# Two experts gathered at a time, results scattered as token rows, a shorter routing chain, and scan decays spread from diagonals built on ScalarE

### Which function is being tuned?

```python
def ssd_scan(x, dt, a_coef, bm, cm, init):          # run once forward, once on flipped tokens
    a_cum = jnp.cumsum(a, axis=-1)                  # a: (batch, chunk of 128 tokens, group, head, token)
    lmat = jnp.exp(jnp.where(causal, a_cum[..., :, None] - a_cum[..., None, :], -jnp.inf))
    cb = jnp.einsum('bclgn,bcsgn->bcgls', cc, bc)
    y_diag = jnp.einsum('bcgrls,bcsgrp->bclgrp', cb[:, :, :, None] * lmat, xdt)
    ...

def moe_ffn(h, router, wg, wu, wd):                 # h 256x1024, wg and wu 8x1024x3584, wd 8x3584x1024
    logits = (h @ router).astype(jnp.float32)
    top_v, top_i = lax.top_k(logits, TOP_K)         # TOP_K = 2
    w = jax.nn.softmax(top_v, axis=-1)
    gates = jnp.einsum('btk,btke->bte', w, jax.nn.one_hot(top_i, N_EXPERTS, dtype=jnp.float32)).astype(h.dtype)
    out = jnp.zeros_like(h)
    for e in range(N_EXPERTS):
        out = out + gates[..., e:e + 1] * swiglu(h, wg[e], wu[e], wd[e])
    return out                                      # then a gated residual add and the final RMSNorm
```

### What was edited?

Experts are taken in pairs. One gather of 256 columns fills the slots of two experts, and its two parts sit between weight units 30 and 36 of the pair before. The scatter takes the slot one-hot matrix as weights and the result rows, split in high and low fp32r halves, as moving data, and gives token rows; VectorE multiplies by the gate as it adds. It now comes after an expert's second unit, the low half of the result is made after VectorE's third unit, and the additions after its sixth. At the end sixteen transposes bring the accumulator back to feature rows, the final norm is one VectorE pass with its gain, and the output leaves in four transfers. In the routing chain the accumulator is cleared before the logits are there, the low token rows are subtracted behind the top-2 steps, and the gates are computed after the first expert's first unit. In the scan ScalarE multiplies the identity by a column of the cumulative sums, four heads side by side, two steps ahead, and one 512-column float32 product with a matrix of ones spreads each direction.

```diff
             def seg(v):
 
-                g, u = divmod(v, 4)
-                c, half = divmod(u, 2)
                 for d in range(2):
                     n = 2 * v + d
+                    pe.wait_ge(rt_ready, n + 1)
                     if n >= 2:
                         pe.wait_ge(mm_ready, n - 1)
-                    for h in range(4):
-                        head = REP * g + 4 * half + h
-                        last = pe.matmul(psum[:, 5 + d, h * P:(h + 1) * P],
-                                         ACUM[:, 2 * d + c, head:head + 1].broadcast_to([P, P]), ident,
-                                         start=True, stop=True)
-                    last.then_inc(seg_ready, 1)
+                    pe.matmul(psum[:, 5 + d, :], ones, RT[:, d, :], start=True, stop=True).then_inc(seg_ready, 1)
...
-            def expert(e, v, second, first=False):
-
-
-                pe.wait_ge(m_p, v + 1 + second)
-                if not isinstance(v, int) or v:
-                    pe.wait_ge(m_silu, 7 * v)
-                    pe.wait_ge(m_act, 7 * v)
+            def gather(n, part):
+
+                if part == 0:
+                    pe.wait_ge(m_p, n + 1)
                 for bank in range(4):
-                    for t in range(4):
-                        k = 4 * (bank % 2) + t
+                    if part:
+                        pe.wait_ge(m_hs, 8 * n + bank + 1)
+                    for t in range(2):
+                        k = 2 * bank + t
                         for b in range(LB):
-                            last = pe.matmul(psum[:, bank, t * P:(t + 1) * P], (TOKH, TOKL)[bank // 2][:, b, k * P:(k + 1) * P],
-                                             PM[:, b, :], start=b == 0, stop=b == LB - 1)
+                            last = pe.matmul(psum[:, bank, t * 2 * P:(t + 1) * 2 * P],
+                                             (TOKH, TOKL)[part][:, b, k * P:(k + 1) * P], PM[b][:],
+                                             start=b == 0, stop=b == LB - 1)
                     last.then_inc(m_gat, 1)
-                if not first:
-                    scatter(v - 1)
+
+            def scatter(v):
+
+                pe.wait_ge(m_trc, 8 * v + 8)
+                pe.wait_ge(m_ael, 7 * v + 7)
+                for half in range(2):
+                    pe.wait_ge(m_yl, 2 * v + 2)
+                    for b in range(LB):
+                        n = 2 * half + b
+                        for i, y in enumerate((YEH, YEL)):
+                            last = pe.matmul(psum[:, (6, 7, 4, 5)[n], :], SLT[:, b * P:(b + 1) * P],
+                                             y[:, half * 512:(half + 1) * 512], start=i == 0, stop=i == 1)
+                        last.then_inc(m_sc, 1)
+
+            def expert(v, q, n, first=False, more=True):
...
+                if q == 0:
+                    pe.wait_ge(m_hs, 8 * n + 8)
+                slots = slice(q * P, (q + 1) * P)
...
+                        if d == 0:
+                            pe.wait_ge(m_acc, 4 * v + 4)
...
                     last.then_inc(m_unit, 1)
+                    if u == 1 and not first:
+                        scatter(v - 1)
...
+                    if q == 1 and more:
+                        if u == 30:
+                            pe.wait_ge(m_silu, 7 * v + 7)
+                            pe.wait_ge(m_act, 7 * v + 7)
+                            gather(n + 1, 0)
+                        elif u == 35:
+                            gather(n + 1, 1)
...
+            gather(0, 0)
+            gather(0, 1)
+            pair(0, 0, first=True)
+            with pe.Fori(1, 3) as p:
+                pair(2 * p, p)
+            most = pe.value_load(flag[0:1, 0:1].bitcast(I32), min_val=0, max_val=L)
+            pair(6, 3, more=False)
...
+            pe.wait_ge(acc_done, 1)
+            for n in range(4):
+                for t in range(2):
+                    for b in range(LB):
+                        last = pe.transpose(psum[:, n, (2 * t + b) * P:(2 * t + b + 1) * P],
+                                            ACC[:, 4 * b + n, t * P:(t + 1) * P], ident)
+                last.then_inc(back_ready, 1)
...
+            def diagonals(v):
+
+                g, u = divmod(v, 4)
+                c, half = divmod(u, 2)
+                for d in range(2):
+                    if v:
+                        act.wait_ge(seg_ready, 2 * v + d - 1)
+                    for h in range(4):
+                        head = REP * g + 4 * half + h
+                        last = act.activation(RT[:, d, h * P:(h + 1) * P], ident, ACT.Copy,
+                                              scale=ACUM[:, 2 * d + c, head:head + 1])
+                    last.then_inc(rt_ready, 1)
...
+            diagonals(0)
+            diagonals(1)
             exps(0)
             states_out(0)
             for v in range(16):
                 g, u = divmod(v, 4)
                 if v < 15:
                     exps(v + 1)
+                if v < 14:
+                    diagonals(v + 2)
...
+            def gathered(n, i):
+                act.wait_ge(m_gat, 8 * n + i + 1)
+                act.activation((HSH, HSL)[i // 4][:, 2 * (i % 4):2 * (i % 4) + 2, :],
+                               psum[:, i % 4, :].rearrange("p (a b) -> p a b", a=2), ACT.Copy).then_inc(m_hs, 1)
...
+                    if first and u == 1:
+                        for i in range(8):
+                            gathered(n, i)
+                    if u == 1 and not first:
+                        results(v - 1)
+                    if q == 1 and more and u >= 34:
...
+            def gates():
...
+            def one_hot(iota, e, n):
+
+                if not isinstance(n, int) or n:
+                    dve.wait_ge(m_gat, 8 * n)
+                for q in range(2):
+                    for b in range(LB):
+                        last = dve.tensor_scalar(PM[b][:, q * P:(q + 1) * P], iota, POS[:, b, bass.ds(e + q, 1)],
+                                                 ASG[:, b, bass.ds(e + q, 1)], ALU.is_equal, ALU.mult)
                 last.then_inc(m_p, 1)
 
-            def add_results(v):
+            def results_low(v):
+                for half in range(2):
+                    cols = slice(half * 512, (half + 1) * 512)
+                    dve.wait_ge(m_y, 2 * v + half + 1)
+                    dve.tensor_tensor(YEL[:, cols], psum[:, 6 + half, :], YEH[:, cols].bitcast(F32), ALU.subtract)\
+                       .then_inc(m_yl, 1)
+
+            def add_results(e, v):
                 for n in range(4):
+                    half, b = divmod(n, 2)
                     dve.wait_ge(m_sc, 4 * v + n + 1)
-                    acc = ACC[:, 2 * n:2 * n + 2, :]
-                    dve.tensor_tensor(acc, psum[:, 4 + n, :].rearrange("p (a b) -> p a b", a=2), acc, ALU.add)\
-                       .then_inc(m_acc, 1)
-
-            def expert(e, v, iota, first=False):
+                    dve.wait_ge(m_acc, 4 * v + n + 1)
+                    acc = ACC[:, 4 * b + 2 * half:4 * b + 2 * half + 2, :]
+                    dve.scalar_tensor_tensor(acc, psum[:, (6, 7, 4, 5)[n], :].rearrange("p (a b) -> p a b", a=2),
+                                             GATE[:, b, bass.ds(e, 1)], acc, ALU.mult, ALU.add).then_inc(m_acc, 1)
+
+            def expert(e, v, q, n, iota, first=False, more=True):
                 for u in range(UNITS):
 
                     dve.wait_ge(m_hi, UNITS * v + u + 1)
                     dve.tensor_tensor(WL[u % PAIRS][:], raw[u % RAWS], WH[u % PAIRS][:].bitcast(F32), ALU.subtract)\
                        .then_inc(m_lo, 1)
                     if u == 2 and not first:
-                        dve.wait_ge(m_acc, 4 * v)
-                        add_results(v - 1)
+                        results_low(v - 1)
+                    if u == 5 and not first:
+                        add_results(e - 1, v - 1)
                     if u == 9:
                         dve.wait_ge(m_tr, 8 * v)
                         for b in range(LB):
-                            last = dve.tensor_scalar(GP[:, b, :], iota, POS[:, b, bass.ds(e, 1)], GATE[:, b, bass.ds(e, 1)],
+                            last = dve.tensor_scalar(SLP[b], iota, POS[:, b, bass.ds(e, 1)], ASG[:, b, bass.ds(e, 1)],
                                                      ALU.is_equal, ALU.mult)
                         last.then_inc(m_gp, 1)
-                    if u == 12:
-                        one_hot(iota, e + 1, v + 1)
+                    if u == 12 and q == 1 and more:
+                        one_hot(iota, e + 1, n + 1)
...
+            dve.memset(RSC[:, 13, 0:1], 0.0).then_inc(acc_done, 1)
             for k in range(KD):
-                residual(1, 1, k, ACC[:, k, :], 1).then_inc(moe_added, 1)
-            norm(4, L)
+                dve.wait_ge(back_ready, k // 2 + 1)
+                residual(1, 1, k, psum[:, k // 2, (k % 2) * L:(k % 2 + 1) * L], 1).then_inc(moe_added, 1)
+            rstd(4, L)
```

(164 more changed lines are left out.)

25 lines of the change are left out of this document (6 added, 19 removed).

### What did one profiled run look like?

How to read it: one execution, slowest core, us unless ns; L and a number is a source line. 1 busy time by engine, 2 the same in 40 slices (tenths; PEclk the granted TensorE clock), 3 DMA queues, 4 the chain that set the end, 5 groups by cost and what they waited for, 6 DMA issues and landing times.

```text
span 2199.1 us, 27047 instructions
## 1 busy us (share of the span) xinstructions
PE 2069.4 (94%) x10116; PEld 1695.4 (77%) x10116; DVE 1524.6 (69%) x1588; ACT 1122.8 (51%) x1133; POOL 95.7 (4%) x133
## 2 busy tenths in 40 slices
PE   5988999999898999888889999999999999999997
PEld 3864678888787988766787888888888888888885
DVE  4887546653355455656537879798887979888895
ACT  3224343222122524424336767677776767777674
POOL 0100000000010000133000000000000000000000
PEclk8998889999999989999988999999999999999998
DMA  8650115532464422300057999999999989999992
GB/s 320 204 193 0 39 63 172 180 121 95 153 233 169 129 86 78 114 3 1 20 192 259 372 326 369 337 358 367 328 364 328 369 325 370 368 324 367 329 368 73
DMA packets 245161, 487.30 MB, mean 222 GB/s; under 512 B 9056, under 2 KB 85984, under 8 KB 244960
## 3 DMA queue, kind: packets, MB, share of 16 engines
q1 hardware_dynamic: 233568, 444.36, 56.6%
q0 software_dynamic: 11520, 41.95, 5.5%
HBM read 485.23 MB, written 1.05 MB: 221 GB/s over the span
## 4 chain that ended last, share of the span: by engine, by line
PE 89%; DVE 5%; ACT 3%; issue 2%; DMA 1%; DVEq 0%; SPq 0%; ACTq 0%
PE psum L450 25%; PE psum L451 25%; PE psum L452 25%; PE psum L854 1%; PE psum L913 1%; PE psum L696 1%; PE psum L587 1%; PE psum L869 1%; PE psum L429 1%; PE psum L566 1%; PE psum L709 1%; ACT psum L1139 1%; DMA buffer<-xT 1%; PE psum L575 1%; ACT dense_hi L992 1%
## 5 line engine op out<-in xcount | busy, mean ns | idle before, releaser
L1816 DVE TENSOR_TENSOR weight_lo<-buffer,weight_hi 128x2048 fp32r<-128x2048 f32 x336 | 769.3, 2290 | 151.1 <-ACT weight_hi L1211 151.1
L1211 ACT ACTIVATE weight_hi<-buffer 128x2048 fp32r<-128x2048 f32 x336 | 644.5, 1919 | 263.7 <-PE psum L452 263.7
L450 PE MATMUL psum<-weight_hi,slots_hi 128*128 128x512 f32 x896 | 355.8, 397 | 0.7 <-ACT slots_lo L1217 0.7
L1338 DVE TENSOR_TENSOR dense_lo<-buffer,dense_hi 128x2048 fp32r<-128x2048 f32 x76 | 174.9, 2301 | 260.3 <-ACT dense_hi L992 259.5
L452 PE MATMUL psum<-weight_hi,slots_lo 128*128 128x512 f32 x896 | 350.1, 391 | 0.0
L451 PE MATMUL psum<-weight_lo,slots_hi 128*128 128x512 f32 x896 | 349.4, 390 | 0.0
L450 PE MATMUL psum<-h_hi,dense_hi 128*128 128x512 f32 (+1 forms) x808 | 305.2, 378 | 17.9 <-DVE h_lo L1310 17.9
L992 ACT ACTIVATE dense_hi<-buffer 128x2048 fp32r<-128x2048 f32 x76 | 145.4, 1913 | 343.5 <-PE psum L452 343.5
L451 PE MATMUL psum<-h_lo,dense_hi 128*128 128x512 f32 (+1 forms) x808 | 306.8, 380 | 0.0
L452 PE MATMUL psum<-h_hi,dense_lo 128*128 128x512 f32 (+1 forms) x808 | 304.9, 377 | 0.0
L452 PEld LDWEIGHTS psum<-weight_hi,slots_lo 128*128 128x128 f32 x896 | 168.5, 188 | 36.1
(11 more groups left out here) (246 smaller groups left out, 2460.9 us busy)
## 6 DMA issues: line engine op xcount, KB each, us to landing
buffer<-moe_w_gate SPq DMA_DIRECT2D x112, 1024.0 KB, 5.1
buffer<-moe_w_up SPq DMA_DIRECT2D x112, 1024.0 KB, 5.2
buffer<-moe_w_down SPq DMA_DIRECT2D x112, 1024.0 KB, 5.0
buffer<-ada_rows POOLq DMA_DIRECT2D x80, 512.0 KB, 5.0
buffer<-ssd_w_in SPq DMA_DIRECT2D x20, 1024.0 KB, 5.2
buffer<-ffn_w_gate SPq DMA_DIRECT2D x11, 1024.0 KB, 5.2
buffer<-ffn_w_up SPq DMA_DIRECT2D x11, 1024.0 KB, 5.1
buffer<-ab_w_in SPq DMA_DIRECT2D x9, 1024.0 KB, 5.2
```

The costliest lines, as they stand in the source:

```text
L450: pe.matmul(dst, wh, xh, start=start, stop=False)
L1211: act.activation(WH[u % PAIRS][:], raw[u % RAWS], ACT.Copy).then_inc(m_hi, 1)
L1338: dve.tensor_tensor(DWL[r][:].rearrange(flat), DRAW[r], DWH[r][:].rearrange(flat).bitcast(F32), ALU.subtract).then_inc(lo_done, 1)
L1816: dve.tensor_tensor(WL[u % PAIRS][:], raw[u % RAWS], WH[u % PAIRS][:].bitcast(F32), ALU.subtract)\
```

### What were the times without the change?

| what | value |
|---|---|
| time, median of 3 (lowest to highest) | 2203.82 us (2203.0 to 2210.88) |
| profiled execution | 2200.88 us, span 2199.1 us |
| PE, DVE, ACT busy over the span | 94%, 69%, 51% |
| chain that ended last | PE 89%, DVE 5%, ACT 3% |
| scan of layer 1, in the chain | from about 932 to 1095 us |
| router product on PE begins; first gather on PE begins; first expert product | 1138.96; 1161.02; 1168.77 us |
| last expert: final product begins; last scatter begins; end | 2171.17; 2172.83; 2199.1 us |

### What was predicted before the run?

The prediction took TensorE to bound the expert stage. Gains of 17 us (experts), 4 us (routing) and 2 us (tail), less 5 us (scan), gave 18 us, so about 2186 us, within 2171 to 2203 us.

### Faster or slower?

The edit cost 0.65% of the run time.

The changed kernel takes 2222.52 us (median of 8 runs) against 2208.43 us of the kernel before in the same session: a ratio of 1.0065, 95% interval 1.004 to 1.0091. It is slower by about 14 us where 18 us of gain were forecast. The profiled execution took 2216.36 us, its span is 2214.6 us.

The account below looks back on a forecast made before the run.

Parts of the forecast that it names:

- ScalarE has room: Scan: ScalarE, busy 55.85 of 151.60 us, can take eight small activations a step, about 2.1 us.
- Up to 4 us in each of three groups, about 5 us in all to stay: Scan: the new activations delay a group's squares and root by up to 4 us; about 5 us in all stays.
- The scan gains little on TensorE: Scan: two wide float32 products should take about 1.8 us, against 1.78 us for a step's sixteen records.
- Gather and scatter lose 3.1 us an expert: Experts: paired gather at about 4 us a pair and scatter at about 1.9 us remove some 3.1 us an expert.
- About 1 us an expert comes back as waits, 17 us over eight stay: Experts: waits for VectorE's low result and additions return about 1 us an expert, leaving 2.1 us, or 17 us over eight.
- Routing and tail: Outside the experts: the routing chain loses some 4 us of work, and the tail gains about 2 us.
- losing case: VectorE's inserted work stalls TensorE by 3 us an expert and the scan loses 12 us: about 2210 us; slower 0.05.

### Why was the prediction wrong?

**The main cause.** The kernel became 14 us slower because its scan became 27 us longer. ScalarE's diagonals, eight small activations of 2.34 us a step, were put between the exponentials and everything else that ScalarE does in a step of the scan. With them there the scan took 189.08 us against 162.31 us before; with the same diagonals made behind that work it took 164.08 us, and the kernel was at 0.9932 of the time before instead of 1.0065. With the scan as before and the rest of the change kept it was at 0.9917. The eight experts, from which most of the gain was to come, gained 3.7 us where 17 were forecast.

**"ScalarE has room."** Right, and beside the point. It was busy 60 of 162 us in the scan before and 97 of 189 us after, and never the bound by its sum. What counted was what stood behind the new instructions in ScalarE's order: the squares of a group start only when the diagonals' 2.34 us are over, and TensorE waits 3.07 us for them at the third group. The Trainium skill says in "PSUM — Partial Sum Buffer", section "Engine vs sequencer instructions", that the queues of ScalarE, VectorE and GpSimd are strict first in, first out; the trace agrees.

**"Up to 4 us in each of three groups, about 5 us in all to stay."** The prediction saw that the diagonals stand ahead of a group's squares and of its root, took the two delays for the most that could be lost (12 us), and expected more than half to be made up. This term failed; it measured 26.8 us, near 9 us a group. The place was right, and the price of the activations nearly so: 2.1 us forecast for eight, 2.34 us measured. What it measured is in two parts.

The first is TensorE's idle time in the scan, which rose by 16.6 us, from 18.2 to 34.8 us. The wait for the squares rose over three groups from 1.9 to 8.8 us and that for the diagonals that VectorE makes from a group's root from 6.5 to 11.9 us. These two alone come to 12.3 us, so nothing of them was made up. New was a wait of 2.7 us that goes back to VectorE's masked products: the high halves of the group before also stood behind the diagonals, VectorE waited for them (9.6 us against 4.9), and the masked products were behind that.

The second is TensorE's busy time, in which the prediction counted no loss: it rose by 10.2 us, from 144.1 to 154.3 us, with no more work, at a granted clock of 0.87 against 0.93. Busy time times granted clock is 134 us in both, by which the lower clock accounts for all of it. After the 3.07 us wait for the squares the clock was 0.50, 1.2 GHz, for some 6 us of steady work, and then 0.89 and 1.00. With the diagonals behind the rest of ScalarE's work the clock was back at 0.92 and the busy time at 145.1 us. The Trainium skill states in "TensorE: Matmul & The Clock Gate", section "What's actually happening", that the throttled level is the default and activity releases it; the rise behind the steady work agrees.

**"The scan gains little on TensorE."** Right. With the wide product and almost no diagonals the scan took 159.70 us, against 162.20 us with the narrow products and none, so 2.5 us. At full clock the two wide float32 products take 1.95 us a step, the same as eight narrow ones.

**"Gather and scatter lose 3.1 us an expert."** Right in work: TensorE's busy time in the expert stage fell from 1002.8 to 979.5 us, 2.9 us an expert. A paired gather takes 3.78 us and a scatter 1.86 us without waits. Seven gathers and seven scatters of 7.02 us lay in the stage before, three gathers and seven scatters lie in it now, so by these rows the work shrank by 24.8 us.

**"About 1 us an expert comes back as waits, 17 us over eight stay."** This size was wrong too, with the right mechanism: 19.7 us came back, where 8 us had been put, and only 3.7 us stayed. The prediction had named both places, the low half of the result and the activation product behind VectorE's additions. The first cost TensorE 6.5 us over the stage, up to 1.1 us at a time, and the second 11.8 us, up to 1.7 us at each of seven experts' starts: nearly all of the stage's idle time. With VectorE making the low half and the additions one unit earlier, in gaps of 1.42 and 2.60 us in which it had waited for ScalarE, the stage took 977.95 us: 25 us less than before, what the work alone was worth. VectorE's own work grew by 7 us over the stage, 0.9 us an expert where 1.4 had been forecast, and was not what held it.

**Routing and tail.** Routing gained 6.4 us where 4 were forecast, the tail 1.1 us where 2 were forecast. Forecast gain of both: 6; measured: 7.5 us, as the two misses have opposite signs. No run took these two apart further.

**The sum.** Forecast -17 -4 -2 +5 = -18 us; measured -3.7 -6.4 -1.1 +26.8, with 1.1 us for the first diagonals ahead of the scan and small rests -1.2, = +15.5 us in the profile. The prediction's losing case, with a chance of 0.05 for any outcome over 0.5% slower, had TensorE stalled by 3 us an expert, and that nearly came; but it put the scan at 12 us, less than half of what came.

### What carries over to other kernels?

When an idle engine is given more work, list what stands behind the new instructions in its order and who waits for that; a share of busy time says nothing of it. Put work that is needed two steps later behind what is needed now: that one move gave back 25 of 27 us here, and moving VectorE's inserted work one unit into its existing gaps gave back 21 us. Where TensorE is the bound, look whether its granted clock falls behind a wait, and add what it will do slower there, by the rows at the lower clock. In the scan that was 10.2 us on top of 16.6 us of waits; in the expert stage, with 19.7 us of waits of at most 1.7 us each between long steady stretches, the granted clock stayed at 1.00.

### What was not expected of the hardware?

A wait of 3.07 us on TensorE was followed by about 6 us at a granted clock of 0.50, in which two wide products took 3.64 instead of 1.95 us. In the scan 16.6 us more of idle time came with 10.2 us more of busy time, and the one move of the diagonals took away nearly all of both. In the kernel before, too, the clock fell to 0.55 in the 3 us behind a group's one-column sums, with a wait of only 0.76 us. So the stage had low stretches already, which are longer in the changed kernel. Whether the wait or the thin work of the one-column sums makes the clock fall was not tested apart.

Eight activations of 128 columns each, with a scale read from a column, took 2.34 us, about 0.29 us each, against 0.61 us for one activation of 512 columns out of PSUM in the same kernel. The Trainium skill gives the same price in "ScalarE: Activation LUTs", section "What ACT_TABLE_LOAD costs": 186 ns and 0.833 ns a column, 93 ns more for a pointer operand, and an overlap of 93 ns back to back, from which comes an estimate of 293 ns each and 2.34 us for eight; the trace agrees.
